# Paired weight loads, a ring of 18 slots, and a rewritten start and end, in a four-layer mixer trunk

## The edit

- The input weights are loaded in units of two slices (one DMA of 4 KB per partition in place of two of 2 KB); v stays in its two pieces. The first four units are still issued in one-slice DMAs. The ring has 18 slots; the room comes from placing the first pass's normalised rows (hin) in the last four blocks of mix.
- The output weights are loaded in 8 pieces of two blocks, after v tiles 3 and 5 in the first pass (1, 3 and 5 in the later ones), after odd A heads, and then one after each C head until all are issued. Each piece has its own semaphore.
- The pooling group weights (w_pg) are laid out on the host by partition. Layer 0's part is loaded in the first pass, the rest in the second.
- The first pass is rewritten: other order of loads, GpSimd no longer waits for x, all norms ahead of the evictions, and spare matmuls between the transposes.
- The sample tile's v rows go to vn in one VectorE instruction; the f32 copy for the output is made by ScalarE and GpSimd.
- The last output tile is worked in two halves, stored by two queues.

```diff
-NSLOT = 14
+NSLOT = 18
...
+def _w_units():
+    cols = {"p": OFF_P, "zb": OFF_ZB, "za": OFF_ZA, "u": OFF_U, "zc": OFF_ZC, "cg": OFF_CG, "xc": OFF_XC, "bg": OFF_BG}
+    def unit(*names):
+        return [(n, cols[n[0]] + n[1] * 128, 128) for n in names]
+    out = [unit(("p", 0), ("p", 1)), unit(("p", 2), ("p", 3))]
+    out += [[("v0", OFF_V, 512)], [("v1", OFF_V + 512, 256)]]
     for h in range(6):
+        out.append(unit(("za", h), ("u", h)))
+        if h in (0, 2):
+            out.append(unit(("zb", h), ("zb", h + 1)))
     for c in range(6):
+        out += [unit(("zc", c), ("cg", c)), unit(("xc", c), ("bg", c))]
     return out
 
+W_UNITS = _w_units()
+W_ORDER = [s for u in W_UNITS for s in u]
...
+        hin = mix[:, 12:16, :].rearrange("p k t -> p (k t)").rearrange("p (s d) -> p s d", s=NHI)
...
+            src = w_in[u.l][:, 8 * u.r0:8 * (u.r0 + 128 * n)]
+            flat = ring[:, pos * 1024:(pos + n) * 1024]
+            off = 0
+            for a in u.parts:
+                k = a.ncols // 128
+                a.ap = flat[:, off * 1024:(off + k) * 1024].rearrange("p (k e) -> p k e", k=8)
+                a.res = res[off:off + k]
+                a.slots = list(range(pos + off, pos + off + k))
+                off += k
+            if idx < 4:
+                for c_ in range(0, 1024 * n, 1024):
+                    emit(POOL, lambda g, c_=c_: g.dma_start(out=flat[:, c_:c_ + 1024], in_=src[:, c_:c_ + 1024]),
+                         dsem=ds)
+                for r_ in res:
+                    r_.w = (ds.sem, ds.count)
+            else:
+                emit(POOL, lambda g: g.dma_start(out=flat, in_=src), writes=res, dsem=ds,
+                     extra=[prev_tok] if prev_tok else [])
...
-            emit(SP, lambda s_: s_.dma_start(out=icnt[:].rearrange("p a b -> p (a b)"), in_=icnt_d),
-                 writes=[R["icnt"]], dsem=d_setup)
...
+        def fill_pe(k):
             def fill(pe):
-                for _ in range(24):
+                for _ in range(k):
                     ins = pe.matmul(bank(7), lhsT=mix[:, 0, 0:128], rhs=mix[:, 0, 0:512], start=True, stop=True)
                 return ins
             emit(PE, fill, reads=R_mix[0], writes=[bank_res[7]])
 
-        def setup_wpg():
-            emit(POOL, lambda g_: g_.dma_start(out=wpg[:], in_=w_pg.rearrange("l g d e -> d (l g) e")),
-                 writes=[R["wpg"]], dsem=d_setup_sw)
+        def load_wpg(l0, l1, ds):
+            emit(POOL, lambda g_: g_.dma_start(out=wpg[:, 4 * l0:4 * l1, :].rearrange("p a b -> p (a b)"),
+                                               in_=w_pg[:, 512 * l0:512 * l1]),
+                 writes=[R["wpg" if l0 == 0 else "wpg1"]], dsem=ds)
...
         def wout_piece(l, k):
             src = w_out[l].rearrange("p (k d) -> p k d", k=16)
-            q4 = k // 4
-            ex = toks_of([R_wout[q4]]) if k % 4 == 0 else []
-            emit(POOL, lambda q: q.dma_start(out=wout[:, k, :], in_=src[:, k, :]), dsem=d_wout[q4], extra=ex)
-            if k % 4 == 3:
-                R_wout[q4].w = (d_wout[q4].sem, d_wout[q4].count)
-                R_wout[q4].r = {}
+            emit(POOL, lambda q: q.dma_start(out=wout[:, 2 * k:2 * k + 2, :], in_=src[:, 2 * k:2 * k + 2, :]),
+                 writes=[R_wout[k]], dsem=d_wout[k])
...
+            R_sv = []
             if is_s:
-                sv = alloc_scr(2)
-                R_sv = [R_scr[sv], R_scr[sv + 1]]
-                stg = scr[:, sv:sv + 2, :].rearrange("p a b -> p (a b)")[:, 0:WA]
-                dve_stt(stg, vps, rs, vg_bc[:], ALU.mult, ALU.mult,
-                        reads=[bank_res[b], bank_res[b + 1], R_stat[si], R["vg_bc"]], writes=R_sv)
+                stg = vstage[:]
+                R_sv = [R["vstage"]]
+                act(stg, vps, AF.Copy, reads=[bank_res[b], bank_res[b + 1]], writes=R_sv)
+            dve_stt(vn[:, j, :], vps, rs, vg_bc[:], ALU.mult, ALU.mult,
+                    reads=[bank_res[b], bank_res[b + 1], R_stat[si], R["vg_bc"]] + R_sv, writes=[R_vn[j]])
+            if is_s:
+                emit(POOL, lambda q: q.tensor_scalar(out=stg, in0=stg, scalar1=rs, scalar2=None, op0=ALU.mult),
+                     reads=R_sv + [R_stat[si]], writes=R_sv)
+                emit(POOL, lambda q: q.tensor_tensor(out=stg, in0=stg, in1=vg_bc[:], op=ALU.mult),
+                     reads=R_sv + [R["vg_bc"]], writes=R_sv)
                 emit(SP, lambda q: q.dma_start(out=vs_o[l], in_=stg), reads=R_sv, dsem=d_vs)
-                dve_copy(vn[:, j, :], stg, reads=R_sv, writes=[R_vn[j]])
-            else:
-                dve_stt(vn[:, j, :], vps, rs, vg_bc[:], ALU.mult, ALU.mult,
-                        reads=[bank_res[b], bank_res[b + 1], R_stat[si], R["vg_bc"]], writes=[R_vn[j]])
...
+        def out_last(g, l, j, s):
+            tiles, sts = GROUPS[g]
+            t = tiles[j]
+            si_ = 0 if j < sts[1][0] else 1
+            b = alloc_banks(2)
+            sa = [alloc_stat(), alloc_stat()]
+            ju = alloc_scr()
+            tm = alloc_scr(2)
+            for half in range(2):
+                def ojob(pe, half=half):
+                    for k in range(16):
+                        ins = pe.matmul(bank(b + half), lhsT=mix[:, k, j * 128:(j + 1) * 128],
+                                        rhs=wout[:, k, half * 512:(half + 1) * 512],
+                                        start=(k == 0), stop=(k == 15))
+                    return ins
+                emit(PE, ojob, reads=[R_mix[k][si_] for k in range(16)] + R_wout, writes=[bank_res[b + half]])
+                act(scr[:, ju, :].bitcast(BF16)[:, 0:512], bank(b + half), AF.Square, reads=[bank_res[b + half]],
+                    writes=[R_scr[ju], R_stat[sa[half]]], scale=float(D) ** -0.5,
+                    accum=stats[:, sa[half]:sa[half] + 1])
+                dve_tt(scr[:, tm + half, :], bank(b + half), post_bc[:, half * 512:(half + 1) * 512], ALU.mult,
+                       reads=[bank_res[b + half], R_stat[sa[half]], R["post_bc"]], writes=[R_scr[tm + half]])
+            c0 = stats[:, sa[0]:sa[0] + 1]
+            c1 = stats[:, sa[1]:sa[1] + 1]
+            emit(POOL, lambda q: q.tensor_tensor(out=c1, in0=c1, in1=c0, op=ALU.add),
+                 reads=[R_stat[x] for x in sa], writes=[R_stat[sa[1]]])
+            rs = rstd_from(sa[1])
+            dst = y_s if t == 16 else y_p[t * 128:(t + 1) * 128, :]
+            R_half = [Res(), Res()]
+            for half in range(2):
+                c = slice(half * 512, (half + 1) * 512)
+                dve_stt(xs[:, s, c], scr[:, tm + half, :], rs, xs[:, s, c], ALU.mult, ALU.add,
+                        reads=[R_xs[s], R_scr[tm + half], R_stat[sa[1]]], writes=[R_half[half]])
+                emit(SP if half == 0 else ACT, lambda q, c=c: q.dma_start(out=dst[:, c], in_=xs[:, s, c]),
+                     reads=[R_half[half]], dsem=d_last[half])
...
-                later_pop(4 if g == 2 else 2)
+                later_pop(2 if h == 0 else 3)
...
-                load_pre(0, ACT)
-                sl = [load_x(0, 0), load_x(0, 1)]
-                sl += [load_x(0, 2, ACT), load_x(0, 3)]
-
-                def after_x(k):
-                    POOL.h.wait_ge(d_xs[k].sem, 16)
-                    POOL.waited[id(d_xs[k].sem)] = 16
+                W0 = wsched[(g, l)]
+                emit(SP, lambda s_: s_.dma_start(out=icnt[:].rearrange("p a b -> p (a b)"), in_=icnt_d),
+                     writes=[R["icnt"]], dsem=d_icnt)
+                sl = [load_x(0, 0)]
+                load_pre(0)
+                sl += [load_x(0, 1), load_x(0, 2), load_x(0, 3)]
+
+                def nr(k):
+                    norm_rows(sl[k], hin[:, k % NHI, :], R_hin[k % NHI])
+
+                def tj(k, n):
+                    t_job(k, k % NHI)
+                    if n:
+                        fill_pe(n)
+
+                def pj(gi, si_):
+                    p_job(g, l, gi, si_)
+
+                ring_try_alloc()
                 warm_up()
-                after_x(0)
+                nr(0)
+                nr(1)
                 ring_try_alloc()
-                norm_rows(sl[0], hin[:, 0, :], R_hin[0])
-                after_x(1)
+                sl.append(load_x(0, 4))
+                tj(0, 8)
+                nr(2)
+                load_wpg(0, 1, d_wpg[0])
                 ring_try_alloc()
-                norm_rows(sl[1], hin[:, 1, :], R_hin[1])
-                sl.append(load_x(0, 4))
-                t_job(0, 0)
-                after_x(2)
+                sl.append(load_x(0, 5))
+                tj(1, 5)
+                nr(3)
                 ring_try_alloc()
-                ring_try_alloc()
-                norm_rows(sl[2], hin[:, 2, :], R_hin[2])
-                sl.append(load_x(0, 5))
-                t_job(1, 1)
-                after_x(3)
+                tj(2, 4)
+                load_vg(0)
+                pb_ = {}
+                nr(4)
+                pb_[0] = p_matmul(g, l, 0, 0)
+                tj(3, 0)
```

(116 more changed lines are left out.)

## The program it belongs to

```python
def trunk_layer(x, pool_buf, conv_buf, start_pos, pre_g, w_in, v_g, w_s, b_s,
                w_pg, pool_scale, conv_w, w_out, post_g):
    h = rmsnorm(x, pre_g)
    proj = jnp.einsum('bld,de->ble', h, w_in)
    u, v, z_a, p, z_b, xc, bg, cg, z_c = jnp.split(proj, IN_SPLITS, axis=-1)
    a_out, vn = chunk_gmlp(u, v, v_g, w_s, b_s)
    b_out, new_pool = pool_mixer(p, pool_buf, start_pos, w_pg, pool_scale)
    c_out, new_conv = short_conv(xc, bg, cg, conv_buf, conv_w)
    mix = jnp.concatenate([a_out * jax.nn.silu(z_a), b_out * jax.nn.silu(z_b),
                           c_out * jax.nn.silu(z_c)], axis=-1)
    out = jnp.einsum('ble,ed->bld', mix, w_out)
    return x + rmsnorm(out, post_g), new_pool, new_conv, vn
```

## Where the time went without the edit

| what | value |
| --- | --- |
| time, median of 3 (lowest to highest) | 2041.61 us (2041.27 to 2044.43) |
| the profiled execution's own time | 2042.29 us |
| its span (slowest core; fastest core) | 2041.2 us (2033.0 us) |
| TensorE (PE) busy in the span | 2003.8 us, 98% |
| VectorE (DVE) / ScalarE (ACT) / GpSimd (POOL) busy | 1170.5 / 629.5 / 522.4 us |
| granted TensorE clock, mean over the span | 0.993 |
| GpSimd's DMA queue (weights): packets, MB, share of 16 engines | 90912, 174.66, 55.9% |
| SyncE's DMA queue (rows, parameters): the same | 109104, 131.46, 23.7% |

### One profiled run, no edit

One profiled execution on the slowest core, in us unless ns is written; L12 is line 12 of the kernel. 1 busy time (PEld: TensorE's weight loads), 2 busy tenths in 40 slices (PEclk: granted clock), 3 DMA queues, 4 the chain that ended last, 5 costly groups with the idle time before them and its releaser, 6 DMA issues.

```text
span 2041.2 us, 38277 instructions; the slowest of 8 cores (2033.0 to 2041.2 us)
## 1 busy us (share of the span) xinstructions
PE 2003.8 (98%) x12288; PEld 1186.2 (58%) x12288; DVE 1170.5 (57%) x1937; ACT 629.5 (31%) x1560; POOL 522.4 (26%) x1032
## 2 busy tenths in 40 slices
PE   6999999999999999999999999999999999999997
PEld 3655565566566466557656546656755655664673
DVE  3754665576565475466575546547657544653763
ACT  3332333323323232232332332323333222232231
POOL 3521421231331131132142123113214212211310
PEclk8999999999999999999999999999999999999999
DMA  9998697788797876859879868686988985758862
GB/s 205 195 191 158 164 211 115 167 150 157 184 182 126 171 162 94 118 147 198 132 198 167 130 167 155 94 158 125 196 166 171 154 123 158 114 82 149 143 114 75
DMA packets 200498, 309.61 MB, mean 152 GB/s; under 512 B 84848, under 2 KB 90096, under 8 KB 198768
## 3 DMA queue, kind: packets, MB, share of 16 engines
q0 software_dynamic: 90912, 174.66, 55.9%
q1 hardware_dynamic: 109104, 131.46, 23.7%
q10 hardware_dynamic: 288, 1.05, 0.2%
HBM read 409.48 MB, written 55.99 MB: 228 GB/s over the span
## 4 chain that ended last, share of the span: by engine, by line
PE 93%; DMA 2%; DVE 2%; issue 2%; ACT 0%; POOL 0%; DVEq 0%; ACTq 0%; POOLq 0%
PE ps L566 61%; PE ps L676 23%; PE ps L536 7%; DMA sb_ring<-w_in 2%; PE ps L763 1%; PE ps L654 1%; DVE sb_pw L386 1%; DMA sb_cstb<-cstb 1%; DVE sb_mix L390 0%; ACT sb_scr L382 0%; DVE sb_scr L390 0%; POOL sb_stats L401 0%; DVE sb_hin L390 0%; DVE sb_xs L386 0%; PE ps L518 0%
## 5 line engine op out<-in xcount | busy, mean ns | idle before, releaser
L566 PE MATMUL ps<-sb_hT,sb_ring 128*128 128x384 bf16 (+1 forms) x8448 | 1329.0, 318 | 9.0 <-DMA sb_ring<-w_in 4.7
L566 PEld LDWEIGHTS ps<-sb_hT,sb_ring 128*128 128x128 bf16 x8448 | 824.7, 98 | 475.8 <-issue 17.9
L382 ACT ACTIVATE sb_scr<-ps 128x384 f32<-128x384 f32 (+3 forms) x664 | 371.1, 563 | 1077.2 <-PE ps L566 508.4
L347 POOL DMA_DIRECT2D sb_ring<-w_in x552 | 296.0, 542 | 919.0 <-PE ps L566 746.8
L676 PE MATMUL ps<-sb_wout,sb_mix 128*128 128x512 bf16 x2176 | 471.6, 379 | 0.0
L676 PEld LDWEIGHTS ps<-sb_wout,sb_mix 128*128 128x128 bf16 x2176 | 212.9, 98 | 255.4
L390 DVE SCALAR_TENSOR_TENSOR sb_scr<-sb_pw,sb_convw,sb_scr 128x384 f32<-128x384 f32 (+1 forms) x336 | 182.1, 542 | 145.3 <-ACT sb_ccarry L382 109.0
L386 DVE TENSOR_TENSOR sb_scr<-ps,sb_scr 128x384 f32<-128x384 f32 (+1 forms) x288 | 151.8, 530 | 131.7 <-PE ps L763 94.9
L399 POOL TENSOR_SCALAR sb_stats<-sb_stats 128x1 f32<-128x1 f32 x204 | 59.0, 289 | 560.0 <-ACT sb_scr L382 555.4
L390 DVE SCALAR_TENSOR_TENSOR sb_hout<-sb_xs,sb_stats,sb_pre_bc 128x1024 bf16<-128x1024 f32 x62 | 79.6, 1284 | 177.7 <-POOL sb_stats L401 177.7
L536 PE MATMUL ps<-sb_ring,sb_hT 128*128 128x512 bf16 (+1 forms) x1088 | 178.8, 326 | 0.0
(11 more groups left out here) (48 smaller groups left out, 501.0 us busy)
## 6 DMA issues: line engine op xcount, KB each, us to landing
sb_ring<-w_in POOLq DMA_DIRECT2D x528, 256.0 KB, 8.5
xd<-sb_xs SPq DMA_DIRECT2D x51, 512.0 KB, 3.5
sb_xs<-xd SPq DMA_DIRECT2D x51, 512.0 KB, 8.6
sb_wout<-w_out POOLq DMA_DIRECT2D x64, 256.0 KB, 12.7
sb_xs<-x_p SPq DMA_DIRECT2D x31, 512.0 KB, 12.0
hd<-sb_hout SPq DMA_DIRECT2D x62, 256.0 KB, 3.9
sb_ring<-w_in POOLq DMA_DIRECT2D x12, 1024.0 KB, 8.4
y_p<-sb_xs SPq DMA_DIRECT2D x16, 512.0 KB, 3.5
```

The lines of the kernel that those rows point to most:

```text
L347: emit(POOL, lambda g: g.dma_start(out=flat, in_=src), writes=a.res, dsem=ds, extra=[prev_tok] if prev_tok else [])
L382: return emit(ACT, lambda a: a.activation(out=out, in_=in_, func=func, scale=scale, **kw), reads=reads, writes=writes)
L566: ins = pe.matmul(bank(b, N), lhsT=wa.ap[:, k, :], rhs=hT[:, k, j0 * 128:j0 * 128 + N], start=(k == 0), stop=(k == 7))
```

## A guess before measuring

The prediction took TensorE to bound the kernel almost everywhere; gains of 8 us (start), 6 (hole), 1.5 (rest) and 2 (end) summed to 17.5 us, counted from 2041.6 us, giving 2024 us, 2015 to 2033 in 8 of 10 cases.

## On the chip

The edit saved 0.5% of the run time.

| what | before | after |
| --- | --- | --- |
| time, median of 6 | 2044.01 us | 2034.2 us |
| ratio, 95% interval | | 0.995, 0.9938 to 0.9962 |
| span of the profiled execution, fastest and slowest core | 2033.0 and 2041.2 us | 2029.0 and 2032.3 us |
| v projection begins in the first pass, 8 cores | 43.1 to 45.3 us | 37.1 to 38.9 us |
| output projection of the first pass begins, 8 cores | 167.6 to 175.5 us | 165.7 to 168.7 us |

Some executions have the cores of a die at a lower clock throughout and are left out of the ratio; the medians from here on are of the others, 2033.8 us for the changed kernel (4 of 6), 2044.0 us before (6), 2045.1 us (11) and 2045.8 us (9) for the kernel before beside the experiments.

What follows compares the result with a forecast made beforehand.

Steps and rivals of the forecast that it cites:

- The start: Before the v projection of the first pass: norms first and weights issued early begin v at about 36 us, minus 8 us.
- The hole: First pass, 100 to 140 us: TensorE's wait behind a late slice shrinks with fewer output and pooling weights ahead, minus 6 us.
- the stretch from 400 to 1000 us: TensorE busy 597.2 of 600 us there, so fewer, larger weight loads and four more slots move what nobody waits for.
- The strongest way to the other side: Full DMA engines deliver no sooner, the start's 8 us return as a longer hole: about 2050 us; slower by over 0.2%: 0.04.
- The rest: Over the whole span: the sample tile's copy, now off the path, leaves TensorE less idle, minus 1.5 us.
- The end: Last matmul to the end of the last add, 5.1 us: working the last tile in halves cuts about 2 us.

## Afterwards

### Why the prediction was right in direction and too large

**The main cause.** TensorE reaches the v projection about 6 us sooner, and the slowest core keeps that through the first pass, because no weight slice comes late any more: the larger weight DMAs take more of DMA engines that are full. The slowest core begins the first output projection at 168.7 us in place of 175.5; these 6.8 us are most of the 8.9 by which the profiled spans differ. No part does it alone. With the new start, but one-slice loads, the old order of loads and the ring of 14 slots, the kernel took 2042.1 us; with everything changed but each pair issued as two DMAs, 2041.8; with everything changed but the ring left at 14 slots, 2041.3; with all of it, 2033.8. The kernel before took 2045.1 us beside the first two, 2045.8 beside the third and 2044.0 beside the last, so each of the three gained about 0.2%, and the whole change 0.5%. The paired loads with the old start took 2059.1 us in their one execution. From 40 to 125 us the weight queue moved 9.62 MB before, 8.95 MB with the pairs split, 10.29 MB with the pairs whole; SyncE's queue moved 7.91, 8.69 and 6.52 MB.

**The start: v at 36 us, 8 us won.** Right in kind, too large: 5.9 us on the slowest core. v began at 37.1 to 38.9 us, 6.3 us sooner at the median core (44.5 to 38.2). Most cores waited for the v weights at the last, 0.8 to 2.0 us. The prediction gave the credit to norms ahead of evictions and early weights, and did not see what protects this: SyncE's wait that holds small loads and the next tiles of x back until v has landed. Without that wait v began at 43.7 to 47.9 us, and the kernel took 2038.2 us in its one execution. No run takes the rest of the new start apart: what the order of the norms, the early weights and the spare matmuls each gave (the clock from 20 to 40 us rose from 0.76 to 0.90 on the slowest cores) is not shown.

**The hole: 6 us, because fewer blocks of output weights stand ahead of the slice.** The prediction held that TensorE's idle time from 100 to 140 us (4.7 us, behind one late slice of input weights) and the lower clock after it would shrink by 6 us. This is the step that failed: on the slowest core v to output projection went only from 131.1 to 130.2 us, 1.0 us in place of 6. The wait for the slice did go; no core of the changed kernel waits for one between v and the output projection. But its price and its reason were wrong. First, its size was read from the slowest core. The 4.7 us wait stood there; the other seven cores of the kernel before waited 0.5 to 2.9 us in all for slices, and at the median core the stretch took 125.7 us, so it had little to give. Other waits took its place on every core (next paragraph): the changed kernel takes 128.5 to 130.2 us for it. Second, moving the blocks later and most pooling weights out did not suffice: with both, but one-slice DMAs, TensorE waited 8.1 to 12.2 us on seven cores for output weights, just those that had been moved later. The prediction had said of the stretch from 400 to 1000 us that fewer and larger loads move what nobody waits for, and in the first pass it gave them no part in the gain. For that stretch it is true (597.2 us busy before, 597.7 after); in the first pass they decide. The profile before held the warning: a DMA share above 1 from 20 to 140 us, where who gets the engines is what counts.

**What the hole became.** The waits moved from weights to SyncE's queue. Stores of rows took 15.6 us in place of 8.1, the biases 25 us; on the slowest core TensorE then waited 1.4 us for the masked spatial weights and 2.2 us behind VectorE, and the clock from 100 to 140 us was 0.96. At the median core, v to output projection grew from 125.7 to 129.5 us, so that only about 3 of the 6 us won at the start were left (the output projection began at 170.7, then at 167.8 us). Three things go together with the slow stores, and without any one of them they are faster: with the pairs split they took 7.8 to 8.4 us per core, with the ring of 14 slots 10.5 to 11.9, and without SyncE's wait for v 9.7 to 11.6. With the ring of 14 slots v to output projection took only 123.5 to 127.0 us: the four slots cost the first pass about 5 us, and the changed kernel was faster in the end because, with 14 slots, some cores lost more behind it (TensorE waited up to 8.3 us for VectorE after the row transposes). Buffering the stores more deeply moved the wait to late tiles of x and gained nothing (2034.9 us). The strongest way to the other side, that the 8 us come back as a longer hole, thus half came true: as waits for small transfers, at nearly full clock, and not to the end.

**The rest: 1.5 us, from the sample tile's copy.** Right: 1.3 us on the slowest cores. TensorE's wait for the sample tile's v rows from 180 us on fell from 3.0 to 1.2 us, on every core.

**The end: 2 us.** Halving the last tile was to cut 2 us; it cut 0.8, so this term was mis-sized as well. The last matmul to the end of the last add fell from 5.1 to 4.6 us. The second half's work still stands in a row behind the last matmul: square (0.70 us), product (0.70), three small GpSimd instructions (1.0 together), two last products (the second's share of the chain 0.75). VectorE's product names the square's statistic among what it reads, so it waits for ScalarE, and an addition on GpSimd is new. Halving two 1.2 us instructions bought little.

### What to carry to other kernels

Where the DMA engines are full, as in this first pass (share 1.03 to 1.06), the size of a DMA can act as a priority: with pairs in place of single slices the weight queue moved 10.29 MB in place of 8.95 and the other queue 6.52 in place of 8.69. So look at who waits for each queue before merging, and at how much room the faster one gets: with 14 slots in place of 18 it took less. A gain at the start survives only if what it needs next also comes sooner, and it is worth holding loads back that are needed later. Read a hole on all cores before pricing it: the metric is the slowest core, and a wait of one core may be a wait of that core alone.

### What the runs showed of the hardware that was not expected

- Larger packets hardly raised the weight queue's own speed: over the span 174.7 MB took 55.9% of the engines' time before and 54.5% after. The Trainium skill ("Perfetto Trace Analysis", DMA Optimizations) says that going from 2 KB to 4 KB or 8 KB can improve throughput dramatically; the 55.9% and 54.5% here show a small gain (2 and 4 KB a partition as written, twice that as read).
- In the full stretch from 40 to 125 us the larger packets raised what the weight queue moved by 15% (10.29 against 8.95 MB, same order of loads), and nearly doubled the time of the 256 KB stores (8.2 to 15.6 us). The Trainium skill ("DMA: Bandwidth & Descriptors", Queues, rings and completion order) says that each DMA engine goes round between queues and switches only at packet boundaries; the shares here agree with that in direction, but with packets of twice the size the ratio of the two queues' engine time rose from 2.3 (73.3 to 31.7%) to only 3.2 (77.7 to 24.6%). Size is not all: with the same large DMAs and 14 slots the ratio was 2.5 (73.1 to 28.7%) and a store took 10.5 to 11.9 us.
- The six row transposes after the first pass held SyncE's queue for 22.8 to 41.8 us on the eight cores of one execution (paired loads, 14 slots). Where they took longest, the DMA engines of core 0 showed a share of 1.56 and moved 40 GB/s from 180 to 190 us; core 4 then showed 1.17 and 160 GB/s. The runs do not show why. The two rows (length, busy us of engines, clock, DMA share, GB/s), core 0 first:

```profile
180.00:190.00 10.00, 10.00 (x48) 4.57 (x47) 4.71 (x4) 2.69 (x6) 2.91 (x7) 1.00 1.56 40
...
180.00:190.00 10.00, 9.95 (x47) 4.51 (x46) 5.05 (x5) 2.35 (x6) 2.59 (x7) 1.00 1.17 160
```
